# A transformer kernel on one core: a second line opened early, blank steps moved, norm sums and decay states reordered

## The chip, the cores and the metric

The kernel runs on 1 core of one Trainium2 chip. The metric is the device time of one execution in microseconds (us), the median of the timed runs. The five engines of the core each run an instruction stream of their own and meet at semaphores: PE (TensorE) multiplies, DVE (VectorE), ACT (ScalarE) and POOL (GpSimd) work on rows of tiles, and SP (SyncE) issues the DMA transfers that bring the weights from HBM.

## The reference

The function runs two blocks after each other on 256 tokens of width 1024, all in fp32. The first prepends 16 meta tokens (272 tokens in layer 0) and has two hybrid layers and a final norm; the second has a feed-forward, a mixer, a feed-forward, an embedding gate and a final norm. Cut to what matters here:

```python
def hybrid_layer(x, norm_g, w_in, ...):            # twice
    h = rms_norm(x, norm_g)
    qa, ka, va, za, qb, kb, vb, zb, ga, gb = split_cols(h @ w_in)
    oa = gqa_attention(rope(norm(qa)), rope(norm(ka)), va) * silu(za)
    ob = neighbourhood_attention(qb, kb, vb, rpb) * silu(zb)   # window of grid neighbours + bias rpb
    ya, yb = oa @ w_o_attn, ob @ w_o_na
    return x + (sigmoid(ga) * ya + sigmoid(gb) * yb) @ w_out

def second_block(x, p, ...):                       # x is rms_norm(first block, final_norm_g)
    h = h + 0.5 * swiglu(rms_norm(h, ffn1_norm), ffn1_w_in, ffn1_w_out)   # d_ff 2816
    h = h + hybrid_mixer(rms_norm(h, mix_norm), ...)
    h = h + 0.5 * swiglu(rms_norm(h, ffn2_norm), ffn2_w_in, ffn2_w_out)
    h = h + sigmoid(rms_norm(h, ple_norm) @ ple_w_gate) * (p @ ple_w_proj)
    return rms_norm(h, final_norm)

# in hybrid_mixer, gated linear attention of 4 heads in chunks of 64 tokens:
#   o = (q * exp(b)) @ state + masked(q k decay) @ v
#   state = exp(b_last) * state + (k * exp(b_last - b)).T @ v
#   y_gla = (rms_norm(o) * silu(gr)) @ gla_w_out
```

## The kernel before

**Lines and units.** Activations lie with features on the partitions and tokens along the free axis. A *line* is 128 output features of a projection: PE's `line` (L1973 to L1991) multiplies 8 tiles of 128 input features (4 for the second projections `ya`, `yb`, 11 for half of a feed-forward `down` line) by their weight blocks of 128 x 128. Every fp32 product is three matmuls, high x high, high x low and low x high, so a line has 24 (12, 33) matmuls. They add up in one PSUM bank; the lines take two or four banks in turn (`line0`, `line1`, `result0`, `result1`), and `line_open` waits until DVE has read what was there before.

**The weight stream.** A unit is 16 weight blocks (1 MB; 11 blocks in `down`). SP loads a unit to one of three `raw` buffers once the low half of the unit three before is made; ACT cuts the high half `w_hi` (L831); DVE makes the low half `w_lo` in four pieces (`lo_to`, L1265), for some kinds of lines POOL does it (L814). DVE's pieces stand between its other work: after each line it calls `lo_after(key)`, which makes the low halves of the units ahead up to a share that grows with the line's place in its unit. `LO_NEED` holds for each line the piece that PE needs.

**Attention.** In each hybrid layer the heads come as jobs; step t issues the scores of job t, then one *filler* line (`za`, `zb`, `ga`, `gb`, `ya`) if `FILLER_AT` has one for t, then the transposes (`turn`, L2117) of job t-1's probabilities, the values of job t-2 and the pair's output of t-3. There are more steps than fillers: six steps of layer 0 and three of layer 1 are blank. A transpose waits for ACT's `turned` and a score bank's maximum on DVE waits for the bias tile `rel`, which SP loads at the place that `rel_unit` derives from the filler positions.

**Second projections.** Behind the last step PE runs the 8 `yb` lines; their input tile k waits for `y_ready`, the last one for DVE's `y_lo` of the last head pair. DVE reads each bank (L1544), and the output lines `out` come after the last `x_lo` (L1319).

**Feed-forward.** 22 pairs of a gate and an up line, then 8 x 2 half lines `down`. The first gate line of ffn0 carries `two_norm_sums` (L2204) ahead of its last tile: four matmuls that add up the squares which POOL sums into `prod` (L796). DVE reads them at L1594, makes the scale and reads the first gate bank.

**The mixer's heads.** For head g PE runs the gate lines `gr` 2g and 2g+1, three matmuls for the decay states (`score<-gv,fall`, L2313, from `fall`, which ACT copies at L1106), and the head's results (L2326), which need the states that DVE makes (L1780, L1784). ACT alternates tanh with root and rstd of the head's norm, each behind a table load.

## Time and profile before

| what | value |
|---|---|
| three timed runs | 1204.3, 1201.43, 1202.46 us, median 1202.46 |
| the profiled execution | 1199.7 us, span 1197.9 us, granted clock 0.993 |
| PE busy | 1149.3 us, 96% of the span |
| DVE, ACT, POOL busy | 829.4, 602.7, 255.5 us |
| chain that ended last | PE 78%, DVE 14%, ACT 3%, issue 2% |
| HBM | 185.50 MB read, 156 GB/s over the span |

PE's tenths in 40 slices are nine nearly everywhere, so no stage leaves PE idle for long; the chain's share of DVE is made of many short stretches in which PE's next matmul hangs on a DVE result. To read what a place costs one goes to the timeline: a row's bracket gives how long the engine stood before it and which instruction released it. Single executions of one kernel differ by some tenths of a per cent here.

### The profile page before, as it was taken

How to read it: one execution, taken by the hardware profiler on the slowest of the kernel's cores; microseconds unless marked ns; L12 is line 12 of the kernel's file. 1: busy time of each engine (PE TensorE's matmuls, PEld its weight loads, DVE VectorE, ACT ScalarE, POOL GpSimd, SP SyncE). 2: the span in 40 equal slices, each digit the busy share in tenths (PEclk: the TensorE clock that was granted, in tenths of full speed). 3: DMA queues.
4: the chain of work that ended last, by engine and by line, in shares of the span. 5: the costliest groups of instructions: out<-in, count | busy, mean ns of one | idle time of the engine just before them, and what ended most of it. 6: DMA issues, size and time to landing. Idle time of an engine off the chain costs nothing.

```text
span 1197.9 us, 23145 instructions
## 1 busy us (share of the span) xinstructions
PE 1149.3 (96%) x9278; PEld 1121.2 (94%) x9278; DVE 829.4 (69%) x1801; ACT 602.7 (50%) x941; POOL 255.5 (21%) x213
## 2 busy tenths in 40 slices
PE   6999999999999998999999999999999999999996
PEld 6999999999999998999999899888899999999995
DVE  6954445879445477887766799577846877776667
ACT  6454545554555546454444553565454554444453
POOL 1065543200756514000000008300561000000000
PEclk9999999999999999999999999999999999999998
DMA  6743353356533633555455443224464555554551
GB/s 241 177 183 126 107 129 108 140 165 166 188 129 112 164 114 141 194 206 182 155 178 194 178 176 142 106 72 154 150 166 147 185 177 177 189 187 148 191 201 36
DMA packets 47978, 188.05 MB, mean 157 GB/s; under 512 B 20856, under 2 KB 24184, under 8 KB 29312
## 3 DMA queue, kind: packets, MB, share of 16 engines
q1 hardware_dynamic: 47872, 186.58, 46.7%
q8 instruction: 74, 1.21, 0.4%
q14 instruction: 32, 0.26, 0.1%
HBM read 185.50 MB, written 1.06 MB: 156 GB/s over the span
## 4 chain that ended last, share of the span: by engine, by line
PE 78%; DVE 14%; ACT 3%; issue 2%; DMA 1%; POOL 0%; SPq 0%; DVEq 0%; ACTq 0%
PE line L1988 48%; PE result L1988 17%; DVE w_lo L1265 4%; PE line L2270 1%; PE turn L2117 1%; PE result L2151 1%; ACT w_hi L831 1%; PE stat L2151 1%; PE score L2098 1%; PE score L2287 1%; PE score L2094 1%; DMA raw<-in_weights 1%; DMA rel<-in_rpb 1%; DVE wide L1547 1%; DVE prod L1544 1%
## 5 line engine op out<-in xcount | busy, mean ns | idle before, releaser
L831 ACT ACTIVATE w_hi<-raw 128x2048 fp32r<-128x2048 f32 (+2 forms) x178 | 321.9, 1810 | 112.6 <-PE line L1988 41.0
L814 POOL TENSOR_TENSOR w_lo<-raw,w_hi 128x512 fp32r<-128x512 f32 x168 | 227.5, 1386 | 572.5 <-ACT w_hi L831 572.5
L1265 DVE TENSOR_TENSOR w_lo<-raw,w_hi 128x512 fp32r<-128x512 f32 (+2 forms) x544 | 337.3, 665 | 4.8 <-ACT w_hi L864 2.6
L1988 PE MATMUL line<-x_hi,w_hi 128*128 128x256 f32 (+1 forms) x1080 | 320.0, 296 | 12.7 <-DVE x_lo L1311 8.5
L1988 PE MATMUL line<-x_hi,w_lo 128*128 128x256 f32 (+1 forms) x1080 | 308.3, 285 | 0.0
L1988 PE MATMUL line<-x_lo,w_hi 128*128 128x256 f32 (+1 forms) x1080 | 307.9, 285 | 0.0
L1988 PEld LDWEIGHTS line<-x_hi,w_hi 128*128 128x128 f32 x1080 | 205.7, 190 | 19.2 <-issue 13.0
L1988 PEld LDWEIGHTS line<-x_lo,w_hi 128*128 128x128 f32 x1080 | 205.2, 190 | 1.7
L1988 PEld LDWEIGHTS line<-x_hi,w_lo 128*128 128x128 f32 x1080 | 205.6, 190 | 0.0
L1988 PE MATMUL line<-y_hi,w_hi 128*128 128x256 f32 (+1 forms) x688 | 203.8, 296 | 1.8 <-DVE y_lo L1520 1.2
L1988 PE MATMUL line<-y_hi,w_lo 128*128 128x256 f32 (+1 forms) x688 | 194.7, 283 | 0.0
L1988 PE MATMUL line<-y_lo,w_hi 128*128 128x256 f32 (+1 forms) x688 | 194.4, 283 | 0.0
L1988 PEld LDWEIGHTS line<-y_hi,w_hi 128*128 128x128 f32 x688 | 129.8, 189 | 3.9 <-DVE y_lo L1520 1.4
L1988 PEld LDWEIGHTS line<-y_lo,w_hi 128*128 128x128 f32 x688 | 129.6, 188 | 1.5
L1988 PEld LDWEIGHTS line<-y_hi,w_lo 128*128 128x128 f32 x688 | 130.0, 189 | 0.0
L1988 PE MATMUL result<-x_hi,w_hi 128*128 128x256 f32 (+1 forms) x232 | 65.5, 282 | 0.0
L1988 PE MATMUL result<-x_lo,w_hi 128*128 128x256 f32 (+1 forms) x232 | 65.4, 282 | 0.0
L1988 PE MATMUL result<-x_hi,w_lo 128*128 128x256 f32 (+1 forms) x232 | 65.4, 282 | 0.0
L956 ACT ACTIVATE probs<-score,top 128x272 f32<-128x272 f32 (+1 forms) x66 | 32.2, 487 | 64.0 <-DVE top L1438 36.8
L1988 PE MATMUL result<-y_lo,w_hi 128*128 128x256 f32 x192 | 54.0, 281 | 0.0
L1988 PE MATMUL result<-y_hi,w_lo 128*128 128x256 f32 x192 | 54.0, 281 | 0.0
L1988 PE MATMUL result<-y_hi,w_hi 128*128 128x256 f32 x192 | 53.9, 281 | 0.0
(335 smaller groups left out, 2193.6 us busy)
## 6 DMA issues: line engine op xcount, KB each, us to landing
raw<-in_weights SPq DMA_DIRECT2D x145, 1024.0 KB, 4.8
raw<-in_weights SPq DMA_DIRECT2D x32, 704.0 KB, 4.1
rel<-in_rpb SPq DMA_DIRECT2D x64, 64.0 KB, 6.5
h<-in_tokens SPq DMA_DIRECT2D x2, 544.0 KB, 6.0
raw<-in_weights SPq DMA_DIRECT2D x2, 512.0 KB, 5.7
rbias<-bias_by_distance SPq DMA_DIRECT2D x8, 128.0 KB, 5.6
out<-wide SPq DMA_DIRECT2D x4, 256.0 KB, 2.2
consts<-in_consts SPq DMA_DIRECT2D x1, 832.0 KB, 6.7
```

What stands on the lines that cost most here:

```text
L814: pool.tensor_tensor(w_lo[:, u % CUT, at], raw[:, u % RAW, at], w_hi[:, u % CUT, at].bitcast(F32), ALU.subtract).then_inc(lo_pool, 1)
L831: act.activation(w_hi[:, v % CUT, first:n], raw[:, v % RAW, first:n], ACT.Copy).then_inc(hi_cut, 1)
L956: act.activation(probs[0:m, place % 2, half * SECOND:half * SECOND + TOK], score_bank[s % 2][0:m, 0:TOK], ACT.Exp, bias=top[0:m, n % 2, 0: ...
L1265: dve.tensor_tensor(w_lo[:, u % CUT, at], raw[:, u % RAW, at], w_hi[:, u % CUT, at].bitcast(F32), ALU.subtract).then_inc(lo_cut, 1)
L1544: dve.scalar_tensor_tensor(prod[:, m % 2, 0:W], gate["b"][:, m, 0:W], 1.0, line_wait((name, "yb", m))[:, 0:W], ALU.add, ALU.mult).then_inc ...
L1547: dve.tensor_tensor(wide[:, m, 0:W], prod[:, m % 2, 0:W], gate["a"][:, m, 0:W], ALU.add).then_inc(full_ready, 1)
L1988: ins = pe.matmul(bank[:, 0:n], stay, move[:, first + k, 0:n], start=(k, m) == (0, 0), stop=(k, m) == (depth - 1, 2))
L2094: ins = pe.matmul(s[:, 0:TOK], qa[:, c, t * P:(t + 1) * P], ka_half[:, half * TOK:(half + 1) * TOK], start=True, stop=True)
L2098: ins = pe.matmul(s[:, 0:TOK], qb[:, c, t * P:(t + 1) * P], kb[:, c, half * TOK:(half + 1) * TOK], start=True, stop=True)
L2117: ins = pe.transpose(turn_bank[:, b * P:b * P + m], probs[0:m, place, first:first + P], ident[0:m, 0:m])
L2151: ins = pe.matmul(single_bank[pair % 2][:, cols], tn[:, b * P:(b + 1) * P], v[:, kt, cols], start=(half, kt) == (0, 0), stop=b == both)
L2270: ins = pe.matmul(bank, stay[:, k], move[:, k], start=(k, m) == (0, 0), stop=(k, m) == (KT - 1, 2))
```

## The change

Five things are changed; no matmul is added or removed.

- **Second projections.** `two_lines` opens `yb0` and `yb1` together: tiles 0 to 2 of both, then tile 3 of both. The banks of both are waited for ahead of the first matmul.
- **Blank steps.** The steps without a filler are 7, 11, ..., 27 in place of 3, 7, ..., 23 (layer 0), and 7, 11, 15 in place of 3, 7, 11 (layer 1). In layer 0 `rel_unit` then puts the bias loads k5 and k6 behind one more weight load each on SP's queue.
- **First feed-forward norm.** The four stat matmuls of ffn0 come after the line up0. DVE makes the rest of the next unit's low half ahead of its wait for them.
- **Low halves.** `lo_after` goes at least as far as the line three ahead needs. That differs from before at the `gq` and `gv` lines of the mixer and where the feed-forward lines turn from gate and up to down.
- **Decay states.** The three state matmuls of a head stand in front of its second gate line, on DVE the states in front of that line's read.

```diff
--- before.py
+++ after.py
@@ -207,7 +207,7 @@
 
     steps = len(JOBS[i]) + TAIL
     blank = steps - len(FILLERS)
-    free = {3 + 4 * n for n in range(blank)}
+    free = {7 + 4 * n for n in range(blank)}
     at = [t for t in range(steps) if t not in free]
     return {t: f for f, t in enumerate(at)}
 
@@ -1272,7 +1272,8 @@
             u = UNIT[key]
             lines, end = len(UNITS[u]), LO_END[min(u + 1, NU - 1)]
             at = UNITS[u].index(key) if lines > 1 else 1
-            lo_to(end + (LO_END[min(u + 2, NU - 1)] - end) * at // lines)
+            far = LO_END[min(u + 2, NU - 1)]
+            lo_to(max(end + (far - end) * at // lines, min(LO_NEED[min(LINE[key] + 3, len(LINES) - 1)], far)))
 
         def newton(r, v, mean, out_=None):
 
@@ -1590,6 +1591,7 @@
 
         key = ("ffn0", "norm")
         m2 = prod[:, 0, 0:SEQ]
+        lo_to(LO_END[STAGES["ffn0"] + 1])
         dve.wait_ge(stat_done, STAT[("final0", "norm")] + 1)
         link(dve.tensor_scalar(m2, stat_bank[:, 0:SEQ], EPS, EPS / 4, ALU.add, ALU.mult))
         dve.tensor_tensor(m2, m2, stat_bank[:, SEQ:2 * SEQ], ALU.add).then_inc(mean_ready, 1)
@@ -1806,8 +1808,8 @@
         dve.wait_ge(level_ready, len(HALVES) + 1)
         for g in range(GH):
             gr_of(2 * g)
+            head_states(g)
             gr_of(2 * g + 1)
-            head_states(g)
             silu_gr(2 * g)
             silu_gr(2 * g + 1)
             if g:
@@ -1988,6 +1990,25 @@
                     ins = pe.matmul(bank[:, 0:n], stay, move[:, first + k, 0:n], start=(k, m) == (0, 0),
                                     stop=(k, m) == (depth - 1, 2))
             ins.then_inc(line_done, 1)
+
+        def two_lines(keys, n, src, depth, first, at, ready):
+
+
+            def tile(key, bank, here, k):
+                hi, lo = unit(key)
+                for m, (stay, move) in enumerate([(hi, src[0]), (hi, src[1]), (lo, src[0])]):
+                    ins = pe.matmul(bank[:, 0:n], stay[:, here + k], move[:, first + k, 0:n], start=(k, m) == (0, 0),
+                                    stop=(k, m) == (depth - 1, 2))
+                return ins
+
+            banks = [line_open(key) for key in keys]
+            for key, bank, here in zip(keys, banks, at):
+                for k in range(depth - 1):
+                    ready(k)
+                    tile(key, bank, here, k)
+            ready(depth - 1)
+            for key, bank, here in zip(keys, banks, at):
+                tile(key, bank, here, depth - 1).then_inc(line_done, 1)
 
         def x_tile(batch):
             return lambda k: pe.wait_ge(x_ready, X_BATCH[batch] + k + 1)
@@ -2186,9 +2207,10 @@
                     values(jobs[t - 2], JOB[i] + t - 2)
                 if t >= TAIL:
                     pair_out(jobs[t - TAIL])
-            for m in range(KT):
-                line((name, "yb", m), W, y_of[name], PAIRS, PAIRS, m % 4 * PAIRS,
-                     ready=(lambda k: pe.wait_ge(y_ready, KT * i + PAIRS + k + 1)) if m == 0 else None)
+            two_lines([(name, "yb", 0), (name, "yb", 1)], W, y_of[name], PAIRS, PAIRS, (0, PAIRS),
+                      ready=lambda k: pe.wait_ge(y_ready, KT * i + PAIRS + k + 1))
+            for m in range(2, KT):
+                line((name, "yb", m), W, y_of[name], PAIRS, PAIRS, m % 4 * PAIRS)
             for m in range(KT):
                 line((name, "out", m), W, x_of[f"mixed{i}"], ready=mixed_tile(i) if m == 0 else None)
 
@@ -2208,11 +2230,13 @@
             name = f"ffn{f}"
             for j in range(FT):
                 if j == 0:
-                    line((name, "gate", j), SEQ, at=0, ready=x_tile(name),
-                         last=(two_norm_sums, lambda: norm_sum(name, SEQ))[f])
+                    line((name, "gate", j), SEQ, at=0, ready=x_tile(name), last=(lambda: norm_sum(name, SEQ)) if f else None)
                 else:
                     line((name, "gate", j), SEQ, at=0)
                 line((name, "up", j), SEQ, at=KT)
+                if (f, j) == (0, 0):
+
+                    two_norm_sums()
             for m in range(KT):
                 for half in range(2):
                     first = half * FT // 2
@@ -2301,9 +2325,6 @@
         for g in range(GH):
             if g:
                 line(("mixer", "gr", 2 * g), SEQ)
-            line(("mixer", "gr", 2 * g + 1), SEQ)
-            if g:
-                head_mean_gla(g - 1)
             pe.wait_ge(kdt_ready, 2)
             for c in (0, 2, 1):
                 if c < 2:
@@ -2314,6 +2335,9 @@
                                 gv[rows, c // 2, g * GDV:(g + 1) * GDV], start=True, stop=True)
                 if c:
                     ins.then_inc(score_done, 1)
+            line(("mixer", "gr", 2 * g + 1), SEQ)
+            if g:
+                head_mean_gla(g - 1)
             for e in range(2):
                 bank = result_open(("mixer", "gla", g, e))
                 pe.wait_ge(level_used, TILES * (len(HALVES) + 1))
```

PE at the start of the second projections of layer 0, before. `line0` and `line1` are the banks of yb0 and yb1.

```order
L1988 MATMUL line0<-y_hi,w_hi 128x272 [waits y_ready]
L1988 MATMUL line0<-y_lo,w_hi 128x272
L1988 MATMUL line0<-y_hi,w_lo 128x272
L1988 MATMUL line1<-y_hi,w_hi 128x272 [waits y_used,lo_cut]
L1988 MATMUL line1<-y_lo,w_hi 128x272
L1988 MATMUL line1<-y_hi,w_lo 128x272
```

PE there in the changed kernel, from the last tile but one of yb0 on.

```order
L2000 MATMUL line0<-y_hi,w_hi 128x272 [waits lo_cut,y_ready]
L2000 MATMUL line0<-y_lo,w_hi 128x272
L2000 MATMUL line0<-y_hi,w_lo 128x272
L2000 MATMUL line1<-y_hi,w_hi 128x272 [waits lo_cut,y_ready]
L2000 MATMUL line1<-y_lo,w_hi 128x272
L2000 MATMUL line1<-y_hi,w_lo 128x272
```

Before, line1 begins behind the last tile of line0; now it begins behind line0's third tile, and its three tiles stand ahead of line0's last.

DVE at the start of ffn0, before: the norm's scale, and the first gate and up banks.

```order
L1594 TENSOR_SCALAR prod<-stat 128x256
L1595 TENSOR_TENSOR prod<-prod,stat 128x256
L1600 TENSOR_TENSOR root<-prod,rstd 128x256
L1281 TENSOR_TENSOR root<-root,rstd 128x256
L1282 SCALAR_TENSOR_TENSOR rstd<-root,rstd 128x256
L1604 TENSOR_SCALAR scale<-rstd 128x256
L1327 TENSOR_TENSOR prod<-line0,scale 128x256
L1265 TENSOR_TENSOR w_lo<-raw,w_hi 128x512 x2
L1327 TENSOR_TENSOR prod2<-line1,scale 128x256
```

DVE there in the changed kernel.

```order
L1265 TENSOR_TENSOR w_lo<-raw,w_hi 128x512 x2
L1596 TENSOR_SCALAR prod<-stat 128x256
L1597 TENSOR_TENSOR prod<-prod,stat 128x256
L1602 TENSOR_TENSOR root<-prod,rstd 128x256
L1282 TENSOR_TENSOR root<-root,rstd 128x256
L1283 SCALAR_TENSOR_TENSOR rstd<-root,rstd 128x256
L1606 TENSOR_SCALAR scale<-rstd 128x256
L1328 TENSOR_TENSOR prod<-line0,scale 128x256
L1328 TENSOR_TENSOR prod2<-line1,scale 128x256
```

Two pieces of w_lo moved from behind the first gate bank's read to ahead of the wait for the sums.

DVE in the mixer's first head, before: `gk_decay` takes the two gate lines, `states` the three states.

```order
L1327 TENSOR_TENSOR gk_decay<-line0,scale 128x256
L1327 TENSOR_TENSOR gk_decay<-line1,scale 128x256
L1780 COPY states<-score1 128x256
L1784 SCALAR_TENSOR_TENSOR states<-states,wide,score0 128x256
L1784 SCALAR_TENSOR_TENSOR states<-states,wide,score1 128x256
L1768 SCALAR_TENSOR_TENSOR gk_decay<-probs,gk_decay 128x256 x2
```

DVE there in the changed kernel.

```order
L1328 TENSOR_TENSOR gk_decay<-line0,scale 128x256
L1782 COPY states<-score1 128x256
L1786 SCALAR_TENSOR_TENSOR states<-states,wide,score0 128x256
L1786 SCALAR_TENSOR_TENSOR states<-states,wide,score1 128x256
L1328 TENSOR_TENSOR gk_decay<-line1,scale 128x256
L1770 SCALAR_TENSOR_TENSOR gk_decay<-probs,gk_decay 128x256 x2
```

The read of the second gate line moved behind the three states.

## Rows read from the trace of the kernel before

**Rows 1.** The page's part 1: busy time, share of the span, instructions.

```profile
PE 1149.3 (96%) x9278; PEld 1121.2 (94%) x9278; DVE 829.4 (69%) x1801; ACT 602.7 (50%) x941; POOL 255.5 (21%) x213
```

**Rows 2.** The waits of PE by releaser: us in all, times, mean us.

```profile
PE result L2326 <- DVE states L1784: 4.4, 4, 1.1
PE turn L2117 <- ACT turned L976: 2.7, 5, 1.1
```

**Rows 3.** Windows (us, PE, PEld, DVE, ACT, POOL busy, PEclk, DMA share, GB/s).

```profile
214.40:227.90 13.50, 13.31 (x105) 12.94 (x103) 13.22 (x25) 6.17 (x11) 6.05 (x7) 1.00 0.44 157
...
478.40:481.40 3.00, 2.92 (x10) 2.58 (x11) 0.81 (x2) 0.93 (x1) 0.22 (x2) 0.51 0.00 0
...
484.10:538.00 53.90, 53.90 (x458) 53.90 (x457) 46.31 (x100) 26.38 (x30) 0.00 (x0) 1.00 0.59 214
```

**Rows 4.** Timeline of DVE and PE, second projections, layer 0: start, us, idle.

```profile
211.28 0.44 DVE L1488 SCALAR_TENSOR_TENSOR gate_a<-gate_a,line 128x272 f32<-128x272 f32 x1 [0.43 <-PE line L1988]
...
213.15 0.44 DVE L1520 TENSOR_TENSOR y_lo<-wide,y_hi 128x272 fp32r<-128x272 f32 x1 [0.49 <-ACT y_hi L1003]
...
213.65 0.39 PE L1988 MATMUL line<-y_hi,w_hi 128*128 128x272 f32 x1 [1.23 <-DVE y_lo L1520]
...
227.98 0.39 PE L1988 MATMUL line<-x_hi,w_hi 128*128 128x272 f32 x1 [0.27 <-DVE x_lo L1319]
```

**Rows 5.** Timeline of PE and DVE in the attention steps of both layers.

```profile
88.37 0.41 PE L2117 MATMUL turn<-consts,probs 128*128 128x128 f32 x2 [0.94 <-ACT turned L976]
...
118.64 0.41 PE L2117 MATMUL turn<-consts,probs 128*128 128x128 f32 x2 [0.17 <-ACT turned L976]
...
174.30 0.69 DVE L1417 TENSOR_TENSOR rel<-rel,consts 128x512 f32<-128x512 f32 x1 [4.92 <-DMA rel<-in_rpb]
...
322.77 0.41 PE L2117 MATMUL turn<-consts,probs 128*128 128x128 f32 x2 [1.15 <-ACT turned L976]
```

**Rows 6.** The bias load's line (L706): from issue to landing.

```profile
DMA to landing us min/median/max: 5.0/6.5/10.7
```

**Rows 7.** Timeline of DVE and PE at the start of ffn0.

```profile
477.25 0.48 DVE L1567 SCALAR_TENSOR_TENSOR x_lo<-wide,small,x_hi 128x256 fp32r<-128x256 f32 x1 [0.58 <-ACT x_hi L893]
...
478.48 2.04 PE L2204 MATMUL stat<-prod,mean_dm 128*128 128x256 f32 x4 [3.67 <-POOL prod L796]
...
480.56 0.42 DVE L1594 TENSOR_SCALAR prod<-stat 128x256 f32<-128x256 f32 x1 [2.82 <-PE stat L2204]
...
495.97 1.29 DVE L1265 TENSOR_TENSOR w_lo<-raw,w_hi 128x512 fp32r<-128x512 f32 x2
...
498.18 0.28 PE L1988 MATMUL result<-x_hi,w_hi 128*128 128x256 f32 x1
```

**Rows 8.** Timeline of PE where it waits for w_lo.

```profile
608.66 0.39 PE L1988 MATMUL line<-act_hi,w_hi 128*128 128x256 f32 x1 [1.32 <-DVE w_lo L1265]
...
725.99 0.39 PE L2270 MATMUL line<-w_hi,x_hi 128*128 128x256 f32 x1 [1.34 <-DVE w_lo L1265]
```

**Rows 9.** Timeline of ACT and PE in the mixer's heads.

```profile
753.93 1.09 ACT L1106 ACTIVATE fall<-score 128x512 f32<-128x512 f32 x2 [6.40 <-PE score L2294]
...
754.09 0.36 PE L1988 MATMUL line<-x_hi,w_hi 128*128 128x256 f32 x1
...
759.93 0.77 PE L2326 MATMUL result<-gate_q,states 128*128 128x64 f32 x5 [1.07 <-DVE states L1784]
...
791.01 0.42 ACT L1115 ACTIVATE probs<-gk_decay 128x256 f32<-128x256 f32 x1 [0.61 <-DVE gk_decay L1327]
...
804.41 0.47 ACT L885 ACTIVATE root<-stat,eps 128x256 f32<-128x256 f32 x1 [1.61 <-PE stat L2009]
...
804.90 1.28 ACT L889 ACT_TABLE_LOAD   x1
...
806.19 0.42 ACT L889 ACTIVATE rstd<-root 128x256 f32<-128x256 f32 x1
...
811.21 0.35 PE L1988 MATMUL line<-x_hi,w_hi 128*128 128x256 f32 x1 [0.75 <-DVE mgate_g L1327]
```

## The prediction, made before the changed kernel ran

> **What bounds the kernel now.** I read the busy times first: TensorE (PE) works for 96% of the span [rows 1], so the time is PE's instructions plus the places where PE stands. No edit adds or removes a matmul, so everything hangs on those places. Next came PE's waits by releaser: the change touches four waits for the decay states, 4.4 us together, and five for a turned probability tile, 2.7 us [rows 2]. Then I read PE's timeline around each place that the diff names; the idle time in its brackets is what an edit can win there. Taken at face value (the idle of every row below) they give about 18 us. The work is in asking what is late next. The profiled execution took 1199.7 us (span 1197.9); the sum is made against it, and 2.8 us are added at the end, because the median of the timed runs is 1202.46. A matmul of 256 columns costs 53.90 / 458 = 0.118 us [rows 3], one of 272 columns 13.31 / 105 = 0.127 us [rows 3].
>
> **A. Two lines open yb.** PE waits 1.23 us for the last y_lo in layer 0 [rows 4], and in layer 1 the same row stands at 436.59 with 1.24. Nine matmuls of yb1 would fill 9 x 0.127 = 1.14 us of it. But line_open of yb1 now stands ahead of the first matmul of yb0, and it waits until DVE has read ya7's bank: 211.28 + 0.44 = 211.72 [rows 4]. The first matmul of yb0 began before that, at 213.65 - 1.23 idle - 9 x 0.127 = 211.28 at the latest. So the 18 matmuls of tiles 0 to 2 end at 211.77 + 18 x 0.127 = 214.05, nearer 214.15 with a slow first one; y_lo is there at 213.15 + 0.44 = 213.59, and the wait is gone. Yet the first bank is now full at 214.5 and not at 214.0, and DVE must read eight banks: from there on it is busy for 13.22 of 13.50 us [rows 3], more than a PE that needs 12 x 0.127 = 1.52 us per line, and PE at the end waits for DVE's x_lo (0.27 us idle at 227.98, [rows 4]). DVE sets that end, and DVE starts 0.4 us later. I take +0.4 in layer 0 and +0.25 in layer 1 (less full there), **+0.6** together. The other end, if DVE catches up, is -1.1 in each.
>
> **B. Blank steps 7, 11, ... instead of 3, 7, ...** A step without its filler line leaves PE to wait for ACT's turned tile. At step 3 that costs 0.94 us in layer 0 and 1.15 in layer 1 (118.64 is one of the later blanks); the first matmul behind a wait shows 0.11 more than its neighbours (0.39 at 608.66 against 0.28 at 498.18, [rows 7, 8]), and with 0.05 of issue I add 0.16 to a wait. At a later blank it costs 0.17 [rows 5]. So the first blank is worth 1.10 and 1.31, and the new ones (27, 15) cost 0.2 and 0.3. In layer 0 DVE stands 4.92 us at 174.30 for a bias load [rows 5], which made PE late by some 0.45 (estimate); that load now comes a step earlier. But the bias loads of the last but one groups go behind one more weight load on SP's queue. The group k5 is then issued by about 173.4 (estimate, one step earlier than the weight load that stands ahead of k6 now) and a landing takes 6.5 us [rows 6], to 179.9, where DVE wants it at 177.2: 2.7 us late, and k6 likewise. DVE's 4.92 us cost PE less than 0.5, so I cost this wait at 0 to 1, and take 0. Sum -1.10 - 0.45 + 0.25 - 1.31 + 0.3 = **-2.3**.
>
> **C. First feed-forward sums after up0.** PE waits 3.67 us for POOL's sum of squares before the four stat matmuls at 478.48. With these behind up0, the last tile of gate0 still waits for x_lo: 477.25 + 0.48 = 477.73 [rows 7], so 478.48 - 477.78 = 0.7 us goes on PE and some 3 us of idle stay. Then 3 + 24 matmuls (3.2 us) and the sums (1.0 us at full clock) end at 482.0, and DVE's first read of them, 480.56 before, comes at 482.1, 1.5 later. The two w_lo pieces that DVE now cuts ahead of that wait give back 1.2 (1.29 for two, [rows 7]); DVE's stream is 0.3 later. That matters: through the gate/up pairs PE has no idle and DVE is busy for 46.31 of 53.90 us [rows 3], and the tightest piece ends at 495.97 + 1.29 = 497.26 for a line at 498.18 [rows 7], 0.92 ahead. PE can come forward by 0.92 - 0.3 - 0.06 (semaphore) = 0.55 and no more: **-0.55**, whatever the start of the stage wins. The granted clock was 0.51 at 478.40 to 481.40 [rows 3], behind the idle stretch. If it halves again behind 3 us of idle, the matmuls of up0 take 1.7 longer (half of 3.4 us), DVE's stream comes 2.0 late and C costs +1.15. The other bound is the full -3.7.
> What the Trainium skill says in TensorE: Matmul & The Clock Gate, "HAM oscillation", is that a cold stretch costs half of its own length. The row's 0.51 agrees.
>
> **D. Low halves led by three lines, in the mixer.** PE waits 1.34 us for w_lo of a gv line at 725.99 [rows 8]. DVE now cuts all four pieces of it one line earlier. The same DVE work stands 1.2 us earlier ahead of a bank read and a level, whose waits have 1 us or more of slack. With the 0.16, **-1.5**; bounds 0 and -1.5.
>
> **F. The same rule at the turn from gate/up to down.** PE waits 1.32 us at 608.66 for the first down line's w_lo [rows 8]; ffn1 has the same row (1096.20, also 1.32). DVE now makes that unit after the line before and the next one after the last: it is ready 1.3 us early. -1.48 each with the 0.16, **-2.96**; bounds 0 and -2.96.
>
> **E. Decay states ahead of the second gate line.** Four stalls of 1.1 us (759.93 is the first, [rows 9]) in which DVE makes states from the three score matmuls. With gr(2g+1), 2.83 us, behind these matmuls, DVE has it done in time. Head 0: the matmuls now stand where gr1 stood, 754.09, and ACT's copies end at 753.93 + 1.09 = 755.02, so 0.97 is waited there and only 0.33 won. Heads 1 to 3 win 1.27 - 0.2 each (two more changes of operand type), 3.5 in all on PE. But then ACT decides: in its loop of weights, tanh, root and table loads it idles only 0.61 a head for this read (791.01, [rows 9]); the rest of its idle is inside the chain of the norm. The squares of head 3 can come 0.6 earlier (the second gate line is read behind the states on DVE, which gives back what the earlier heads win), w_hi and a table load (1.28 us) stand ahead of the root, and its idle of 1.61 closes: root at 804.41 - 1.61 - 0.6 = 802.2, 2.2 earlier. Everything behind it, up to the bank read that PE waits for at 811.21 (0.75 idle, [rows 9]), moves by 2.2. **-2.2**; PE stands some 2.9 us in one place there instead. Bounds 0 (ACT is the loop) and -5.1 (4.4 + 0.75).
> By the Trainium skill, ScalarE: Activation LUTs, "What ACT_TABLE_LOAD costs", a table switch is a load of 1283 ns and a drain of 1380 ns. The rows have 1.28 us (804.90) and the next ACTIVATE at 806.19, 0.01 us behind its end [rows 9], so no such drain shows; by the page's figure two switches would make ACT's loop 2.8 us longer, and E would win nothing.
>
> **Sum.** +0.6 - 2.3 - 0.55 - 1.5 - 2.96 - 2.2 = -8.9. Profiled 1190.8; against the median 1202.46 - 8.9 = **1193.6 us**, written 1193.5.
>
> **Rivals.**
> R1, the stalls go at face value. For it: PE has no other idle in most stages. Then A gives -2.2, B -2.7, C -2.4 to -3.7, D and F -4.5, E -4.4 to -5.1: -16.2 to -18.2, 1184 to 1186. Against it: DVE's 13.22 of 13.50, the 0.92 and ACT's 0.61.
> R2, PE's clock halves where the change leaves one long stretch of idle in place of several short ones: behind 3 us at gate0 and 2.9 us at dq. Each stretch of 3.4 us at 0.5 costs 1.7. For it: 0.51 at 478.40 behind 3.67 us idle. Then -8.9 + 3.4 = -5.5, 1197.
> R3, slower by the bias loads of layer 0. Their landing reaches 10.7 us [rows 6]. If the three groups k5 to k7 land 4.2 later than the median, k6 is 2.7 + 4.2 - 0.3 = 6.6 late and the others 3.9, 14.4 us, if PE stands for all of it: -8.9 + 14.4 = +5.5, 1208. It decides from 11.3 us of such waits. Against it: 4.92 us of DVE cost PE under 0.5.
> R4, the parts win no more than they lose: A and C at their bad ends and E at 0, 1202.46 + 0.6 + 1.2 - 2.3 - 4.5 + 1 = 1198.5; with D and F half, 1200.7, within what can be told from no change.
>
> **How the numbers follow.** Forecast (1188 to 1196) 0.57; R1 0.14; R2 0.18; R4 0.08; R3 0.03. No change here means within 0.2%, 2.4 us, about what a measurement of this kernel can tell. Faster: 0.57 + 0.14 + 0.18 and half of R4 = 0.93 less 0.02 for R2's tail = 0.91; same 0.06; slower 0.03. The range reaches to the middle of R1 and past R2: 1186 to 1198.5. The terms' own bounds (B +1, C +1.7, E up to -2.9) fit in it.
>
> **What would show it.** A: PE's wait at y_lo gone, DVE without idle through yb, PE's first out line no earlier. B: the turned waits of 0.9 and 1.1 gone, a DVE wait for rel behind step 25. C: PE idle of about 3 us at x_lo, no wait on POOL's prod, w_lo waits at a gate/up line if DVE is late; PEclk in that stretch. D and F: no w_lo wait at gv and down. E: a wait of 1 us on the copies at head 0, none on the states, one of about 3 us behind dq for mgate_g. The forecast fails if DVE has room in yb or the feed-forward (then faster), or if ACT follows PE in the heads.

## The result: -0.24%, and the profile after

| | median, us | runs |
|---|---|---|
| before | 1201.24 (1197.59 to 1204.3) | 20 |
| changed | 1198.9 (1195.26 to 1205.19) | 20 |
| changed / before | 0.9976, 95% interval 0.9965 to 0.9988 | |

The change is faster, by 0.24% (0.12 to 0.35%), 2.9 us (1201.24 x 0.0024); the two medians alone differ by 2.3. I had forecast -8.9 us and 1193.5, with a range up to 1198.5: the direction was right, the size three to four times too large, and the time lies outside the range.

The profiled execution of the changed kernel took 1199.29 us with a span of 1197.2. The line of its page that answers to [rows 1]:

```profile
PE 1152.8 (96%) x9278; PEld 1124.3 (94%) x9278; DVE 823.8 (69%) x1801; ACT 602.0 (50%) x941; POOL 252.7 (21%) x213
```

Its waits of PE on the places of the change (us in all, times, longest):

```profile
PE line L1990 <- DVE mgate_g L1328: 3.7, 3, 3.1
...
PE line L1990 <- DVE x_lo L1568: 3.3, 2, 3.0
...
PE turn L2138 <- ACT turned L976: 1.8, 6, 0.8
...
PE line L2000 <- DVE gate_a L1489: 1.1, 2, 0.5
...
PE result L2350 <- DVE states L1786: 0.9, 1, 0.9
...
PE score L2334 <- ACT fall L1106: 0.8, 1, 0.8
```

The waits that the change aimed at are nearly all gone: states 4.4 to 0.9 [rows 2], POOL's prod gone, w_lo at the gv line and at both turns to down gone. Two waits of about 3 us stand instead, for x_lo at ffn0 and for mgate_g in the mixer. And PE is busy for 3.5 us longer with the same 9278 instructions, so some of the same matmuls ran slower. Windows of the changed kernel show where, in three places (us, PE, PEld, DVE, ACT, POOL busy, PEclk, DMA share, GB/s):

```profile
477.00:483.60 6.60, 5.85 (x27) 5.85 (x28) 2.23 (x3) 2.28 (x3) 1.01 (x3) 0.50 0.41 159
...
681.40:684.80 3.40, 3.40 (x16) 3.20 (x16) 2.04 (x5) 2.39 (x2) 0.00 (x0) 0.54 0.84 308
...
811.20:814.80 3.60, 3.60 (x20) 3.60 (x19) 2.47 (x6) 3.05 (x6) 0.00 (x0) 0.53 0.59 180
```

and those of the kernel before, where the clock was low at 478 [rows 3] and once more in the heads:

```profile
681.40:684.80 3.40, 3.40 (x29) 3.35 (x28) 2.10 (x6) 2.32 (x3) 0.00 (x0) 1.00 0.69 282
795.40:798.80 3.40, 3.40 (x18) 3.40 (x17) 3.08 (x8) 1.04 (x4) 0.00 (x0) 0.50 0.00 0
...
811.20:814.80 3.60, 3.59 (x29) 3.35 (x30) 3.50 (x9) 3.35 (x6) 0.00 (x0) 1.00 0.39 105
```

PEclk is the granted clock: 0.5 is 1.2 GHz in place of 2.4. A stretch of 3.4 us at 0.5 does 16 to 18 matmuls where full clock does 29.

**Where the time went.** Both traces have the same weight lines in the same order, so I took the start of the same line matmul in both. The table gives by how much a stretch of the program became longer (+) or shorter (-) than in the kernel before, for the changed kernel and those of the experiments; each entry is worked out from two such pairs of starts. "Start" is up to 80 us, where nothing is changed, and shows what single executions differ by. B are the attention steps, A the second projections up to the first `out` line, ffn0's start runs to the turn to `down`, the mixer's start up to the gv line at 725, D from there to the heads, and the heads to about 820, with the `dq` and `mg` lines behind them.

| kernel | start | B, layer 0 | A, layer 0 | B, layer 1 | A, layer 1 | ffn0's start | F, ffn0 | mixer's start | D | heads | F, ffn1 | median, us | before, us |
|---|---|---|---|---|---|---|---|---|---|---|---|---|---|
| changed | +0.08 | -0.56 | +0.52 | -0.33 | +0.26 | +2.24 | -1.58 | +1.51 | -1.23 | -0.06 | -1.59 | 1198.9 | 1201.24 |
| c_undone | +0.37 | +0.07 | +0.41 | -0.34 | +0.24 | +0.12 | -1.58 | 0.00 | -1.23 | +0.03 | -1.59 | 1197.15 | 1201.05 |
| c_alone | +0.82 | -0.18 | 0.00 | +0.01 | -0.01 | +2.00 | +0.01 | +0.01 | +0.01 | +0.04 | 0.00 | 1201.92 | 1201.05 |
| c_between | +0.37 | -0.58 | +0.41 | -0.37 | +0.26 | +0.51 | -1.58 | 0.00 | -1.21 | -0.02 | -1.59 | 1195.85 | 1201.05 |
| e_undone | +0.77 | -0.53 | +0.39 | -0.32 | +0.23 | +1.15 | -1.58 | +1.53 | -1.21 | -1.65 | -1.59 | 1197.87 | 1201.05 |
| best_no_e | +1.13 | +0.13 | +0.41 | -0.35 | +0.26 | -0.14 | -1.58 | +1.52 | -1.24 | -1.58 | -1.59 | 1195.97 | 1200.89 |
| best_e_reads | +2.70 | -0.58 | +0.41 | -0.37 | +0.26 | -0.66 | -1.58 | +1.51 | -1.25 | +0.27 | -1.59 | 1197.01 | 1200.89 |
| best_no_e_no_a | +0.13 | -0.54 | +0.21 | -0.38 | -0.03 | -0.39 | -1.58 | +1.50 | -1.21 | -1.57 | -1.59 | 1193.63 | 1200.89 |
| b_alone | +0.75 | -0.55 | +0.01 | -0.36 | -0.05 | +1.13 | +0.01 | +1.46 | -0.03 | -1.57 | -0.01 | 1199.95 | 1200.89 |
| lazy_two_lines | +0.10 | +0.17 | -0.01 | -0.36 | -0.04 | +0.53 | -1.58 | -0.02 | -1.25 | +3.15 | -1.59 | 1196.8 | 1201.84 |
| best_no_b | +0.98 | +0.07 | 0.00 | +0.01 | -0.01 | +0.74 | -1.58 | 0.00 | -1.21 | -0.01 | -1.59 | 1196.16 | 1201.84 |
| e_alone | +0.11 | +0.19 | 0.00 | 0.00 | -0.01 | +0.17 | +0.01 | +0.01 | +0.03 | +0.05 | -0.01 | 1203.73 | 1201.84 |
| df_alone | +0.16 | +0.41 | +0.01 | -0.01 | 0.00 | +0.17 | -1.58 | +1.52 | -1.21 | -1.62 | -1.59 | 1198.31 | 1201.84 |
| best_again | +0.88 | -0.25 | +0.01 | -0.36 | -0.04 | -0.17 | -1.58 | 0.00 | -1.21 | -0.06 | -1.59 | 1196.34 | 1202.12 |
| best_e | +0.70 | -0.57 | +0.01 | -0.37 | -0.03 | +0.66 | -1.58 | 0.00 | -1.24 | -0.01 | -1.59 | 1195.94 | 1202.12 |
| warm_ffn | +1.00 | +0.40 | 0.00 | -0.31 | -0.04 | -1.69 | -1.58 | -0.03 | -1.19 | -0.12 | -1.59 | 1193.42 | 1202.12 |
| warm_dq | +0.56 | +0.27 | -0.01 | -0.33 | -0.03 | +0.34 | -1.58 | +1.51 | -1.26 | -1.57 | -1.59 | 1194.23 | 1202.12 |
| warm_both | +1.64 | +0.73 | -0.01 | -0.31 | -0.02 | -1.69 | -1.58 | 0.00 | -1.25 | -1.59 | -1.59 | 1193.3 | 1201.58 |
| warm_ffn_again | +0.65 | +0.08 | 0.00 | -0.30 | -0.03 | -1.71 | -1.58 | +1.47 | -1.24 | 0.00 | -1.59 | 1194.9 | 1201.58 |

The first row adds up to -0.74, the difference of the spans being -0.7. The column "mixer's start" holds the half clock at 681 us. It stands in 9 of the 19 kernels, with each of the parts and without it (b_alone and df_alone have it, c_alone and e_alone not), so I take it for a draw of the single execution; it costs 1.5, and the kernel before happened not to have it in its profiled execution. It is not independent of the heads. Of the twelve kernels without E, six have it, and five of these keep the full clock in the heads; all six that lack it lose the clock in the heads, the kernel before among them. Without the 1.5 the profiled difference is -2.2, near the timed 2.3 to 2.9.

### The profile page after: what moved, and what is told of

Its sections match the earlier page's. It is cut to its first block, busy times and chain, and to the rows that moved or that the text cites. A ratio compares the mean times of both kernels' runs of the same rounds, so it can differ in the third digit from the quotient of the medians.

```text
span 1197.2 us, 23157 instructions
## 1 busy us (share of the span) xinstructions
PE 1152.8 (96%) x9278; PEld 1124.3 (94%) x9278; DVE 823.8 (69%) x1801; ACT 602.0 (50%) x941; POOL 252.7 (21%) x213
## 3 DMA queue, kind: packets, MB, share of 16 engines
q8 instruction: 74, 1.21, 0.4%
## 4 chain that ended last, share of the span: by engine, by line
PE 76%; DVE 15%; ACT 5%; issue 2%; DMA 1%; POOL 0%; SPq 0%; DVEq 0%; ACTq 0%
PE line L1990 46%; PE result L1990 17%; DVE w_lo L1265 5%; PE line L2294 2%; ACT w_hi L831 1%; PE turn L2138 1%; PE result L2172 1%; PE stat L2172 1%; PE score L2311 1%; PE score L2115 1%; PE score L2119 1%; DMA raw<-in_weights 1%; DMA rel<-in_rpb 1%; DVE prod L1836 1%; DVE root L1291 1%
## 5 line engine op out<-in xcount | busy, mean ns | idle before, releaser
L814 POOL TENSOR_TENSOR w_lo<-raw,w_hi 128x512 fp32r<-128x512 f32 x168 | 224.7, 1370 | 574.1 <-ACT w_hi L831 574.1
L1990 PE MATMUL line<-y_hi,w_lo 128*128 128x256 f32 (+1 forms) x680 | 192.3, 283 | 0.0
L1990 PE MATMUL line<-y_lo,w_hi 128*128 128x256 f32 (+1 forms) x680 | 192.0, 282 | 0.0
```

What stands on the lines that cost most here:

```text
L814: pool.tensor_tensor(w_lo[:, u % CUT, at], raw[:, u % RAW, at], w_hi[:, u % CUT, at].bitcast(F32), ALU.subtract).then_inc(lo_pool, 1)
L1990: ins = pe.matmul(bank[:, 0:n], stay, move[:, first + k, 0:n], start=(k, m) == (0, 0), stop=(k, m) == (depth - 1, 2))
```

## The experiments

In all of them the theories speak of parts: A (two lines opened together), B (blank steps), C (ffn0's norm sums), D and F (`lo_after`, at the gv line and at the turns to down), E (decay states). Medians are over 5 to 12 runs and a single execution spreads over some 4 to 6 us; parts of one microsecond are read from the table above and the medians only support them.

### C: late sums

c_undone and e_undone take one part out of the changed kernel, c_alone puts C alone into the kernel before. c_between has, from the changed kernel:

```diff
                 else:
                     line((name, "gate", j), SEQ, at=0)
-                line((name, "up", j), SEQ, at=KT)
                 if (f, j) == (0, 0):
                     two_norm_sums()
+                line((name, "up", j), SEQ, at=KT)
...
-        lo_to(LO_END[STAGES["ffn0"] + 1])
         dve.wait_ge(stat_done, STAT[("final0", "norm")] + 1)
```

> The changed kernel with part C taken back: the four stat matmuls of ffn0 again ahead of gate0's last tile, DVE's wait without the two w_lo pieces ahead of it. Theory 1 (late sums): in the changed kernel the matmuls of up0 and the sums ran at half clock, DVE's first read of the sums came 3 to 4 us late, and PE paid for it in two w_lo waits of 0.6 us; C costs about 2.1 us in all. Then this kernel is 2 us faster than the changed one, near 1196.8 against 1198.9, its delta against before at the line up3 (498 us) is near 0 in place of +2.1, no w_lo wait in gate/up pairs. Rival (a clock that falls by chance): C itself is worth -0.55 and the half clock of that profile was a draw of one execution; then this kernel is 0.5 us slower than the changed one, 1199.4.

> Before with part C alone. Theory 1: half clock from the idle at x_lo through the sums, 6 to 7 us of it in place of 3.4, DVE's first read of the sums at 483 to 484 in place of 480.6, w_lo waits of 0.6 us at two gate/up lines, PE at the end of the feed-forward 2 us later than in before; time +2 (0.17%). Rival (chance): the clock is full from 481 on, no w_lo wait, PE 0.5 earlier, time -0.5.

> The changed kernel with the four stat matmuls of ffn0 between gate0 and up0, and without the two w_lo pieces ahead of DVE's wait. Theory 1 (what counts is when DVE gets the sums): gate0's last tile starts at x_lo, 0.7 us sooner than the sums did in before, the sums follow three matmuls later at half clock, about 480.8, so DVE's read is within 0.5 us of before's 480.56 and no w_lo wait shows in the gate/up pairs; PE is 0 to 0.7 us earlier than in before at 498; time 2.1 to 2.8 us under the changed kernel, 1196.1 to 1196.8. Rival (chance): like the changed kernel within 0.5 us, 1198.9.

Measured: c_undone 0.9965 (0.9951 to 0.9979) of before, c_alone 1.0002 (0.9985 to 1.0019), c_between 0.9955 (0.9938 to 0.9973). The stretch at ffn0's start is +2.24, +2.00 and +1.15 with C (1.8 in the mean); with the sums where they were it is 0, +0.12, +0.17, +0.17 and +1.13 (0.3), between the lines -0.66 to +0.74 in nine kernels (0.2). The plain difference, 1.5, holds some luck. Every one of these 17 kernels has a half clock here, in some for 3.4 us and in some for twice that. Two of them, e_undone with C and b_alone without:

```profile
479.80:483.20 3.40, 3.40 (x19) 3.40 (x18) 0.27 (x1) 0.11 (x1) 0.00 (x0) 0.50 0.61 183
```

```profile
477.00:483.80 6.80, 5.51 (x22) 5.18 (x23) 2.83 (x7) 4.57 (x8) 1.01 (x3) 0.50 0.00 0
```

Sorted by that length, the short one gives +1.15 with C, 0 to +0.17 in the old place and -0.66 to -0.14 between the lines; the long one +2.00 and +2.24, +1.13, and +0.34 to +0.74. So at equal length C costs 1.0 us, the longer half clock costs another 1.0 or so whatever the place, and the place between the lines is about 0.5 better than the old one. C drew the long one in two of three, the old place in one of five, the place between in five of nine; these are too few to say that a place brings it. The timeline of PE and DVE in the changed kernel:

```profile
477.75 0.58 PE L1990 MATMUL line<-x_hi,w_hi 128*128 128x256 f32 x1 [2.97 <-DVE x_lo L1568]
...
483.67 1.03 PE L2226 MATMUL stat<-prod,mean_dm 128*128 128x256 f32 x4
...
484.74 0.42 DVE L1596 TENSOR_SCALAR prod<-stat 128x256 f32<-128x256 f32 x1 [5.30 <-PE stat L2226]
...
493.83 0.39 PE L1990 MATMUL line<-x_hi,w_hi 128*128 128x256 f32 x1 [0.45 <-DVE w_lo L1265]
...
500.28 0.39 PE L1990 MATMUL result<-x_hi,w_hi 128*128 128x256 f32 x1 [0.47 <-DVE w_lo L1265]
```

and of DVE in c_alone and c_between:

```profile
485.21 0.42 DVE L1595 TENSOR_SCALAR prod<-stat 128x256 f32<-128x256 f32 x1 [5.04 <-PE stat L2205]
```

```profile
480.67 0.42 DVE L1595 TENSOR_SCALAR prod<-stat 128x256 f32<-128x256 f32 x1 [2.83 <-PE stat L2225]
```

DVE gets the sums 4.2 us later than in [rows 7] (480.56) and waits for them 5.3 us, because up0's 24 matmuls run ahead of them and at half clock, and then PE waits twice for w_lo. From the end of x_lo to DVE's read of the sums it is 5.9 to 7.1 us in the three kernels with C and 2.0 to 2.8 in the fourteen others without the filling of below, and only the three have the two w_lo waits. What counts here is when DVE gets the sums. The rival (C itself worth -0.55, the half clock a chance) falls as far as C's cost goes: no kernel of the 17 is without a half clock here. It holds for the length. No kernel has C with the clock up, so what the late sums would cost at full clock is not shown.

### E: the decay states

> The changed kernel with part E taken back (states behind the second gate line again). Theory 1 (E's gain is paid back by the clock): E wins 1.5 us on the way to dq2 but leaves one idle stretch of 3.1 us there, behind which the clock is at half for 3.4 us (1.4 to 1.7 us on lines that set the end); E is worth 0 to -0.2. Then this kernel is level with the changed one (within 0.3 us of 1198.9), with four stalls of 1.1 us at the states, no half clock behind 811 and the half clock at 795 back. Rival (the stalls count): E is worth -2.2 and this kernel comes 2.2 us slower, 1201.1.

Measured 0.9970 (0.9955 to 0.9985), 1.0 us under the changed kernel, beside the expected "level": the four stalls are back and the stretch of the heads is nevertheless 1.6 shorter. The reason is in ACT's rows; where before it idled 1.61 us ahead of the root at 804.41 [rows 9], e_undone has:

```profile
799.69 0.40 ACT L1130 ACTIVATE th<-result 128x256 f32<-128x256 f32 x1
799.95 1.94 ACT L831 ACTIVATE w_hi<-raw 128x2048 fp32r<-128x2048 f32 x1
801.91 1.28 ACT L885 ACT_TABLE_LOAD   x1
803.21 0.47 ACT L885 ACTIVATE root<-stat,eps 128x256 f32<-128x256 f32 x1
```

With the clock up at 795, ACT does not wait for PE's sums at all; its own loop sets the root, 3.52 us behind the last square (`th<-result`), and nothing stands between the end of the table load and the root. The 1.61 us of idle which the forecast spent belonged to the half clock of that one execution: of the 20 traces three have an idle ahead of this root, before, c_alone (the row below, half clock from 797.8) and lazy_two_lines (3.14 us, half clock from 793.8), and they are the three whose clock was low between 793 and 802.

```profile
807.11 0.47 ACT L885 ACTIVATE root<-stat,eps 128x256 f32<-128x256 f32 x1 [1.61 <-PE stat L2010]
```

E can win nothing on an ACT that is full: in the changed kernel the last square is at 800.22 and the root at 803.73, 3.51 behind.

The three next kernels start from c_between. best_no_e is without E, best_no_e_no_a without E and A, best_e_reads keeps E and has on DVE:

```diff
         dq_of(0)
         dq_of(1)
-        head_gated(GH - 1)
...
-        gate_of("mg", 0)
-        gate_of("mg", 1)
+        for m in range(2):
+            scaled_line(("mixer", "mg", m), mgate["g"][:, m]).then_inc(gate_raw, 1)
+        head_gated(GH - 1)
+        for m in range(2):
+            lo_after("mixer", "mg", m)
```

> The kernel with the sums between gate0 and up0 (1195.9 us), with part E taken back. Theory 1 (E's long stretch of idle costs a half-clock stretch): without E four stalls of 1.1 us come back at the states but no idle of 3 us and no half clock behind dq1; between the line at 726 us and the end of ffn1's gate/up lines this kernel wins 0.5 to 1.5 us against the one with E: 1194.5 to 1195.4. Rival (the four stalls are worth more than that): 1197 to 1198.

> The same kernel with E kept, and on DVE the reads of the two gate banks mg0 and mg1 ahead of the last head's norm. Theory 1: PE's idle of 3.2 us ahead of dq2 is only the wait for a bank that DVE reads behind ACT's root and rstd; with the reads ahead of these, PE stands under 1 us there, no half clock follows, and E's stalls are won: 2.5 to 3.5 us against the kernel with E, 1192.5 to 1193.5, if w_lo for the lines behind (cut behind the norm) is still in time. Rival (ACT's loop is the bound): the idle moves to the next line that needs ACT's w_hi or DVE's w_lo, a wait of 2 to 3 us at dq3 to dq5, and the time stays at 1195.9.

Measured: best_no_e 1195.97, beside 1195.85 for c_between on another chip, so the times do not tell E; its heads' stretch is -1.58. best_e_reads 1197.01: PE's idle is not shortened, it moves one instruction on:

```profile
813.19 0.65 PE L2366 MATMUL score<-index_k,index_q 64*128 64x128 f32 x4 [3.17 <-ACT th L1163]
```

The score matmul needs a bank that ACT reads behind the gates' tanh, and that stands behind root and rstd. The rival (ACT's loop is the bound) held.

e_alone is the kernel before with E only:

> Before with part E alone. Theory 1 (ACT's loop sets when dq2 can start, with E or without): PE reaches dq0 3 us earlier and stands some 3 us ahead of dq2, half clock for 3.4 us behind it, and at the weights lines of 820 us it stands where before stood within 0.3 us, 1.5 us behind executions of kernels without E whose clock stayed up at 795: time the same to 1 us slower, 1200.9 to 1202. Rival (my forecast): -2.2.

Measured 1.0019 (1.0000 to 1.0037), 1203.73 against 1201.84: if anything slower. In its trace the heads are +0.05, with the half clock at 810 to 813.5 us.

### Is it the clock? Filling the idle

PE's half clock stood behind each long idle, but so far only side by side with it. The next kernels fill the idle with matmuls that nobody reads, so that no other engine's order changes. They start from best_no_e_no_a, which is c_between without E and A. best_e is that kernel with E, warm_dq is best_e with the matmuls ahead of `dq2`, warm_ffn is best_no_e_no_a with them ahead of gate0's last tile, and best_again is best_no_e_no_a itself once more:

```diff
+        WARM = 22
+
+        def idle(bank, x, count):
+            for c in range(count):
+                pe.matmul(bank[:, 0:SEQ], x[:, c % 4, 0:P], x[:, c % 4, 0:SEQ], start=True, stop=True)
...
             for k in range(depth):
+                if key == ("ffn0", "gate", 0) and k == depth - 1:
+                    idle(score_bank[0], src_hi, WARM)           # warm_ffn, warm_both
...
+            if n == 1:
+                idle(result_bank[1], x_of["mixer"][0], WARM)    # warm_dq, warm_both
             if n % 2 and n // 2 + 2 < SH:
                 line(("mixer", "dq", n // 2 + 2), SEQ)
```

> The fastest kernel so far with part E in it. Theory 1: half clock for 3.4 us behind the idle of 3 us ahead of dq2, 1.5 to 1.7 us behind the kernel without E at the lines of 820 us where that one's clock stayed up: 1.5 slower in time. Rival (E is worth -2.2 or nothing): faster or the same.

> The same kernel with E and 22 extra matmuls (2.6 us, their result unused) in PE's idle of 3.2 us ahead of dq2. Theory 1 (E's loss is the half clock behind that idle and nothing else): the clock stays at full from 806 to 815 us, the lines behind dq2 run 1.5 us sooner than in the kernel with E alone, and the kernel is level with the one without E whose clock stayed up (ACT's loop sets when dq2 starts): 1.4 to 1.7 us faster than best_e. Rival (E's loss comes from ACT's or DVE's order): the lines behind dq2 stand where they stood with E.

> The fastest kernel so far (B, D, F, sums between gate0 and up0) with 22 extra matmuls of 256 columns (2.6 us, their result unused) in PE's idle of 3.1 us ahead of gate0's last tile. Theory 1 (the half clock behind that idle is what the idle brings): the matmuls run in time that PE stood anyway, the granted clock stays at full through gate0, the sums and up0, these run 1.5 us sooner and DVE's read of the sums comes 0.7 to 1 us sooner: 1.2 to 1.7 us faster than the same kernel without them. Rival (the half clock there is not tied to the idle): the clock falls in the same place, time the same.

> The fastest kernel so far again (B, D, F, sums between gate0 and up0, no A and no E), beside the three others on one chip. Expected 0.5 to 0.6% under before, between the kernel with E (1.5 us slower) and the one with the extra matmuls at ffn0 (1.5 us faster).

Measured on one chip: best_e 1195.94, warm_dq 1194.23, best_again 1196.34, warm_ffn 1193.42 (0.9929 of before, 0.9917 to 0.9941). Windows of best_e around dq2, then PE's idle ahead of it:

```profile
804.00:807.50 3.50, 0.43 (x6) 0.30 (x3) 3.25 (x9) 2.04 (x3) 0.00 (x0) 1.00 0.00 0
807.50:811.00 3.50, 3.50 (x19) 3.50 (x18) 2.86 (x7) 3.25 (x6) 0.00 (x0) 0.53 0.45 150
```

```profile
807.23 0.36 PE L1989 MATMUL line<-x_hi,w_hi 128*128 128x256 f32 x1 [3.07 <-DVE mgate_g L1328]
```

and of warm_dq, windows, then PE's timeline there:

```profile
807.50:811.00 3.50, 3.22 (x28) 3.04 (x27) 3.35 (x8) 2.98 (x5) 0.00 (x0) 1.00 0.00 0
811.00:815.50 4.50, 4.50 (x39) 4.19 (x37) 3.41 (x9) 2.43 (x5) 0.00 (x0) 1.00 0.92 263
```

```profile
805.98 2.86 PE L1977 MATMUL result<-x_hi 128*128 128x256 f32 x22
809.12 0.36 PE L1995 MATMUL line<-x_hi,w_hi 128*128 128x256 f32 x1 [0.28 <-DVE mgate_g L1328]
```

22 extra matmuls make the kernel faster: the clock stays up, and the heads' stretch is -1.57 against -0.01. It is then where kernels without E stand when their clock stays up (-1.57 to -1.65, five kernels), so E itself is worth 0.0. Without E the heads can also lose the clock by chance at 770 to 800 us (+0.04 to -0.12 in five kernels, 0 in the one before, +3.15 in one); with E and without the filling they lose it each time, in six of six. In the mean of the traces E costs 0.5 in this column, and 0.2 when the mixer's start, with its own half clock, is added to it. At ffn0 the same, window of best_again and then of warm_ffn:

```profile
477.50:484.50 7.00, 6.40 (x35) 6.00 (x36) 3.66 (x9) 5.28 (x8) 1.02 (x3) 0.76 0.00 0
```

```profile
477.50:484.50 7.00, 6.54 (x50) 6.05 (x50) 3.43 (x10) 5.48 (x8) 1.02 (x3) 1.00 0.06 26
```

The stretch is -1.69 against -0.17. The three traces with the filling at ffn0 have no half clock there and give -1.69 to -1.71; the 17 without it all have one. The traces carry this result more than the medians do: best_again was 2.7 us slower than the same kernel's first timing (1193.63), so the 2.9 us between best_again and warm_ffn are in part the spread of such timings. Nor do the medians confirm that E makes the kernel 1.5 slower: E reads as -0.4 in one pair (best_e against best_again) and as +1.0 (changed against e_undone) in another.

> B, D, F, the sums between gate0 and up0, E, and 22 extra matmuls (result unused) in each of the two idle stretches of PE, ahead of gate0's last tile and ahead of dq2. Theory 1: both gains stand beside each other, -1.7 at ffn0 and -1.6 at the heads against before, and E's heads have no waits that bring the clock down by chance at 770 or 795 us as the kernel without E has in some executions: 1192.5 to 1193.5, level with or up to 1 us under warm_ffn. Rival (the gains overlap in DVE's backlog): 1194.2 as with the matmuls at dq2 alone.

> The kernel without E and with the extra matmuls at ffn0 again, beside warm_both on one chip. Expected as before, 1193.4 (0.71% under the kernel before); if E with its idle filled is worth something, warm_both is under it.

Measured 1193.3 (0.9930, 0.9914 to 0.9947) and 1194.9 (0.9945, 0.9925 to 0.9965). The two gains stand beside each other in one trace, -1.69 and -1.59. In median warm_both is level with warm_ffn's first timing and 1.6 under the second, where the intervals overlap. It is the version to keep: 8.3 us under before and 5.6 under the changed kernel (1198.9).

### A and B: the second projections and the blank steps

> The kernel with the sums between gate0 and up0, with parts E and A taken back (yb0 and yb1 one after the other). Theory 1 (DVE's reads bound the second projections): without A the first bank is full 0.4 us sooner and DVE's stream starts sooner, so the first out line starts 0.4 us earlier in layer 0 and 0.25 to 0.3 in layer 1 than with A: 0.7 us faster than the same kernel with A. Rival (A fills PE's wait): 2.2 us slower.

Measured 1193.63 (0.9940, 0.9920 to 0.9959), 2.3 us under best_no_e; its second timing, best_again, gave 1196.34, so of these 2.3 the traces explain 0.7 at most. A's two columns are +0.39 to +0.52 and +0.23 to +0.26 in the six kernels that have it; -0.01 to +0.21 and -0.05 to 0.00 in those without. PE in the changed kernel waits for the bank, as forecast, and DVE's first read comes at 214.46:

```profile
211.48 0.36 PE L2000 MATMUL line<-y_hi,w_hi 128*128 128x272 f32 x1 [0.54 <-DVE gate_a L1489]
...
214.46 0.44 DVE L1545 SCALAR_TENSOR_TENSOR prod<-gate_b,line 128x272 f32<-128x272 f32 x1 [1.20 <-PE line L2000]
...
228.02 0.39 PE L1990 MATMUL line<-x_hi,w_hi 128*128 128x272 f32 x1 [0.27 <-DVE x_lo L1320]
```

PE reached the second projections 0.5 us earlier than before, and its wait for x_lo at the end is the one of [rows 4], at 228.02 in place of 227.98. The traces of layer 0 show where A's 0.4 us arise: DVE's first read starts 1.2 us behind the end of the last y_lo in the six kernels with A and 0.8 us in the fourteen others, and PE's first out line starts 10.4 us behind that read in all twenty. lazy_two_lines opens yb1's bank only behind yb0's nine matmuls:

```diff
-            banks = [line_open(key) for key in keys]
-            for key, bank, here in zip(keys, banks, at):
+            banks = []
+            for key, here in zip(keys, at):
+                banks.append(line_open(key))
+                bank = banks[-1]
                 for k in range(depth - 1):
```

> The fastest kernel so far (B, D and F, sums between gate0 and up0, no E) with part A in another form: yb1's bank is waited for behind yb0's nine matmuls, not ahead of them. Theory 1 (DVE's eight bank reads bound the second projections, and A lost because it delayed the first of them): PE starts yb0 as early as without A, DVE's first read comes no later, PE's first out line starts within 0.1 us of the kernel without A in both layers, so 0.7 us are won against A's form and nothing against the kernel without A, 1193.6. Rival (A fills PE's wait once it opens late): 2 us faster than the kernel without A, 1191.6.

Measured by trace: A's columns -0.01 and -0.04, no loss and no gain. PE's wait of 1.23 us for y_lo is gone, it stands 0.32 us for DVE's read of the first bank instead, and nothing comes of it, since DVE's eight reads set the end. (Its median, 1196.8, does not tell: two half-clock stretches at 772 and 797 us cost this execution 3.15 in the heads.)

> Before with part B alone (blank steps 7, 11, ... in place of 3, 7, ...). Theory 1 (the wait mostly moves to the first blank that is left, and DVE's late bias tiles take the rest): step 3's 1.1 us is gone in layer 0, but a turned wait of 0.4 near 192 and a rel wait of DVE near 195 come, and at yb0 PE is 0.3 to 0.5 us ahead; in layer 1 a wait of 0.8 at step 7 stands where step 3's was 1.15, and 0.3 us are won; without A these 0.7 us reach the out lines: 1200.4 against 1201.1. Rival (my forecast): -2.3.

> The fastest kernel so far with part B taken back (blank steps 3, 7, ...). Theory 1 (B is worth 0.95 us): waits of 1.10 and 1.31 at step 3 back, the waits at 192 and 339 gone, the first out lines 0.5 us later in layer 0 and 0.4 in layer 1: 1194.6 against 1193.6. Rival (my forecast, B is worth 2.3): 1195.9.

best_no_b is best_no_e_no_a with B taken back. Measured: b_alone 1199.95 (0.9993, 0.9976 to 1.0009), best_no_b 1196.16. In layer 1 B gives -0.30 to -0.38 in all 15 kernels that have it. In layer 0 it gives -0.53 to -0.58 in seven of them and -0.25 to +0.73 in eight, -0.15 in the mean, where the four kernels without B have -0.18 to +0.41, +0.12 in the mean: 0.3 won. In layer 1 the big stall moved to the first blank that is left. In layer 0 step 3's stall is gone, and the late bias tile decides what remains. In the seven kernels DVE waits 2.8 to 3.4 us for it near 190 us and PE does not wait behind it; in the eight it waits 3.7 to 4.7 us, and PE stands 0.6 to 1.6 us for `turned` near 193 us, the longer the later the tile. Of warm_both, the latest:

```profile
192.54 0.69 DVE L1418 TENSOR_TENSOR rel<-rel,consts 128x512 f32<-128x512 f32 x1 [4.69 <-DMA rel<-in_rpb]
...
195.10 0.30 PE L2145 MATMUL turn<-consts,probs 128*128 128x128 f32 x1 [1.56 <-ACT turned L976]
```

Of the changed kernel, the second late tile in layer 0 and the stall in layer 1:

```profile
195.80 0.69 DVE L1418 TENSOR_TENSOR rel<-rel,consts 128x512 f32<-128x512 f32 x1 [1.87 <-DMA rel<-in_rpb]
...
339.10 0.41 PE L2138 MATMUL turn<-consts,probs 128*128 128x128 f32 x2 [0.80 <-ACT turned L976]
```

### D and F alone

> Before with the new lo_after alone (D and F). Theory 1: the waits of 1.32, 1.34 and 1.32 for w_lo gone, 1.5 us won at each of the two turns to down, 1.5 at the gv line of which DVE's earlier pieces give 0.3 back some 10 us later: -4.2 in all, 1196.7, and so more than the whole change won. Rival (a piece that is made earlier delays DVE's other work as much): -1 or less.

Measured 0.9970 (0.9949 to 0.9992), -3.5 us; by trace -1.58, -1.21 and -1.59, -4.4 in all. By trace this edit of `lo_after` alone is worth more than the whole change.

## Why the prediction was wrong, step by step

| part | forecast | measured by trace | verdict |
|---|---|---|---|
| A | +0.6 | +0.7 (0.4 + 0.25) | right, by its mechanism |
| B | -2.3 | -0.6 (-0.3 and -0.35) | direction right, nearly four times too large |
| C | -0.55 | +1.0 to +1.5 | wrong in sign |
| D | -1.5 | -1.2 | right; the 1.5 was won, 0.3 given back some 10 us later |
| F | -2.96 | -3.2 | right |
| E | -2.2 | 0 to +0.5 | wrong |
| sum | -8.9 | -3.3 to -2.3 | |

The timed difference is -2.9, or -2.3 between the two medians.

**C.** The step that failed is the one on the clock: "the sums (1.0 us at full clock) end at 482.0". They ended at 484.7, because half clock covered gate0's last tile and all of up0, and DVE came not 1.5 but 4.2 us late. I had seen the 0.51 and had the case as R2, at +1.15 for this place and a chance of 0.18. It should have been the likeliest: 3 us of idle stayed, beside 3.67 in [rows 7] behind which [rows 3] showed the fall. R2's price of +1.15 is what e_undone measured, whose low clock lasted 3.4 us; in the changed kernel it lasted 6.6 us and more, and the stretch cost 2.24. That part was bad luck, since kernels without C draw the long one too. The bound that carried the term (a DVE stream with 0.9 us to spare) was right, and it is why PE paid.

**E.** The step that failed is "its idle of 1.61 closes: root at 802.2". That idle came from a half clock at 795.4 to 798.8 in the profiled execution itself. Where that half clock is absent (e_undone), ACT's root follows its own loop and starts 3.5 us behind the last square with the stalls of the states or without. So E bought nothing; the idle that I spent as slack was the trace of 1.6 us of bad luck. R2's second half then held too: half clock behind dq's idle, in all six traces that have E without the filling.

**B.** "So the first blank is worth 1.10 and 1.31, and the new ones cost 0.2 and 0.3" took the wait for a property of step 3. In layer 1 it moved to step 7, where 0.80 of 1.15 us stayed: the first blank step pays. In layer 0 the term that failed is the late bias tile, costed at 0 because "DVE's 4.92 us cost PE less than 0.5". That held at its old place; at the new one a DVE wait over 3.5 us cost PE 0.6 to 1.6 us, in eight of 15 kernels.

Of the rivals, R2 named the mechanism that the runs show, at both places, and held 0.18; its time of 1197 is 1.9 too low, mostly by B. R1 (face value) and R3 (bias loads at their slowest) did not happen. R4, parts that lose what others win, has the nearest time, 1198.5; it held a chance of 0.08 and names no cause. I kept it small because its parts seemed independent; C's and E's misses both hang on PE's clock.

The Trainium skill, TensorE: Matmul & The Clock Gate, "HAM oscillation", says that a long idle gap of PE brings throttled matmuls behind it and that the cost is half of the throttled time. The rows agree: 0.53 over 3.6 us at 811 and 1.5 to 1.6 us between best_e and warm_dq. The prediction asked this of its two long idles in R2 alone, and left it out of the sum.

## What to carry to other kernels

Where the tensor engine is the bound, count a wait of some 3 us twice: for its own length, and for the half clock behind it, 1.5 to 1.7 us for 3.4 us of it in this kernel where PE is busy all through. Several short waits can be cheaper than one long one, and if the long one can't be shortened, matmuls into a free bank may pay for themselves. Before an idle in one profiled execution is spent as slack, look at the granted clock just ahead of it. Compare executions with equal stretches of low clock, or a draw is read as an effect. And test a change of several parts one by one: here the edit of `lo_after` won 4.4 us, A and C lost about 2 of it, and together they looked like a small gain.
